# Stick-breaking values as plain fp32 matmuls on unsplit value weights and sums

**Trace summary.** How to read it: one execution, slowest core, us unless ns; L and a number is a source line. 1 busy time by engine, 2 the same in 40 slices (tenths; PEclk the granted TensorE clock), 3 DMA queues, 4 the chain that set the end, 5 groups by cost and what they waited for, 6 DMA issues and landing times. The chain is left out here.

```text
span 724.0 us, 9230 instructions; the slowest of 8 cores (697.9 to 724.0 us)
## 1 busy us (share of the span) xinstructions
PE 666.4 (92%) x3465; PEld 573.9 (79%) x3465; DVE 504.9 (70%) x683; ACT 351.0 (48%) x520; POOL 98.8 (14%) x91
## 2 busy tenths in 40 slices
PE   3999999999999999899899999299999899699994
PEld 3888788878888889798788898289989898588862
DVE  3875666686676746646666789389889954779866
ACT  5774655575666624433444650153343232656453
POOL 1000100000000010110100010032253536100000
PEclk9977888888899979899999999699999999599998
DMA  6866688968899973453611220768343310744583
GB/s 208 261 185 201 205 263 275 286 212 254 291 291 285 273 244 134 158 170 99 222 56 65 92 85 12 232 258 293 126 175 117 117 66 0 274 163 146 153 274 124
DMA packets 41883, 132.87 MB, mean 184 GB/s; under 512 B 4736, under 2 KB 11024, under 8 KB 41200
## 3 DMA queue, kind: packets, MB, share of 16 engines
q1 hardware_dynamic: 37664, 117.87, 50.6%
q0 software_dynamic: 4176, 14.43, 5.8%
HBM read 118.13 MB, written 14.16 MB: 183 GB/s over the span
## 5 line engine op out<-in xcount | busy, mean ns | idle before, releaser
L750 DVE TENSOR_TENSOR w_lo<-raw,w_hi 128x512 fp32r<-128x512 f32 x178 | 120.0, 691 | 65.9 <-ACT w_hi L597 61.8
L597 ACT ACTIVATE w_hi<-raw 128x512 fp32r<-128x512 f32 x178 | 109.1, 629 | 101.5 <-PE acc L994 47.0
L992 PE MATMUL acc<-y_hi,w_hi 128*128 128x512 f32 (+3 forms) x288 | 110.4, 383 | 11.0 <-DVE w_lo L750 11.0
L993 PE MATMUL acc<-y_lo,w_hi 128*128 128x512 f32 (+3 forms) x288 | 109.8, 381 | 0.0
L994 PE MATMUL acc<-y_hi,w_lo 128*128 128x512 f32 (+3 forms) x288 | 109.7, 381 | 0.0
L992 PEld LDWEIGHTS acc<-y_hi,w_hi 128*128 128x128 f32 x288 | 57.9, 201 | 20.8 <-DVE w_lo L750 11.0
L1000 PE MATMUL acc_own<-w_hi,own_hi 128*128 128x512 f32 x160 | 68.6, 429 | 0.9 <-DVE w_lo L750 0.6
L1472 PE MATMUL s_u<-s_w_hi,s_x_hi 128*128 128x512 f32 (+1 forms) x192 | 66.6, 347 | 0.9 <-DVE s_x_lo L1413 0.9
L1001 PE MATMUL acc_own<-w_lo,own_hi 128*128 128x512 f32 x160 | 67.2, 420 | 0.0
L1002 PE MATMUL acc_own<-w_hi,own_lo 128*128 128x512 f32 x160 | 67.2, 420 | 0.0
L1474 PE MATMUL s_u<-s_w_hi,s_x_lo 128*128 128x512 f32 (+1 forms) x192 | 66.5, 347 | 0.0
(11 more groups left out here) (266 smaller groups left out, 1419.3 us busy)
## 6 DMA issues: line engine op xcount, KB each, us to landing
raw<-in_w_own SPq DMA_DIRECT2D x54, 512.0 KB, 6.4
a_wo_raw<-in_w_out SPq DMA_DIRECT2D x32, 512.0 KB, 4.5
raw<-in_w_fold SPq DMA_DIRECT2D x16, 512.0 KB, 5.1
s_x_raw<-in_x_nat SPq DMA_DIRECT2D x16, 512.0 KB, 3.7
s_v_raw<-in_w_sbv SPq DMA_DIRECT2D x16, 512.0 KB, 5.0
left<-in_w_own SPq DMA_DIRECT2D x13, 512.0 KB, 6.6
share<-in_w_own SPq DMA_DIRECT2D x13, 512.0 KB, 5.9
folded<-fold_out POOLq DMA_DIRECT2D x8, 768.0 KB, 4.8
```

Of the source, the lines that this page charges most:

```text
L597: nc.scalar.activation(w_hi[r][:, 0:width], src[:, cols], ACT.Copy).then_inc(hi_made, 1)
L750: nc.vector.tensor_tensor(w_lo[r][:, 0:width], src[:, cols], w_hi[r][:, 0:width].bitcast(F32), ALU.subtract).then_inc(lo_made, 1)
L992: nc.tensor.matmul(out, w_hi[r][:, cols], y_hi[:, k, toks], start=k == 0, stop=False)
L993: nc.tensor.matmul(out, w_hi[r][:, cols], y_lo[:, k, toks], start=False, stop=False)
```

**Old kernel.**

| | before |
|---|---|
| time, median of 3 executions (lowest, highest) | 710.66 us (709.28, 781.09) |
| profiled execution: span of its slowest core | 724.0 us |
| spans of the 8 cores in it | 697.9 to 724.0 us |
| TensorE busy | 666.4 us (92%) |
| VectorE busy | 504.9 us (70%) |
| ScalarE busy | 351.0 us (48%) |
| GpSimd busy | 98.8 us (14%) |
| HBM traffic over the span | 183 GB/s |

**Computes.**

```python
h = rmsnorm(x, norm_g)
sb_q, sb_k, sb_v, sb_gate, ... = split(h @ w_in)
# per head, strictly causal
z = q . k * D ** -0.5
log_beta, log_1m_beta = log_sigmoid(z), log_sigmoid(-z)        # masked
w = exp(log_beta + (reverse cumsum of log_1m_beta) - log_1m_beta)
o_sb = w @ v                                # v = h @ W_v, this head's columns
o_sb = head_rmsnorm(o_sb) * silu(sb_gate)   # then w_out, residual, final norm
```

**Modification.** The value weights W_v are no longer split: `values` reads them as they were loaded, in float32. The sums are scaled once, by ScalarE, to float32, and are not split either. `values` makes one fp32 matmul of 128 columns per head and chunk where there were two fp32r ones of 256 and 128 columns. The result o takes 1024 columns of PSUM and not 2048; two further banks (`spare`) still serve the turns at the start. The weights' buffer is released by `values` and not by GpSimd's split. The result is copied out in two halves by ScalarE and VectorE, where one copied and the other then added. GpSimd's gate work no longer has its place between chunks.

```diff
--- before.py
+++ after.py
@@ -1255,23 +1255,21 @@
         v_raw = [sb(f"v_raw{r}", [P, SEQ]) for r in range(X_RAW)]
         x_hi = [sb(f"x_hi{r}", [P, SEQ], F32R) for r in two]
         x_lo = [sb(f"x_lo{r}", [P, SEQ], F32R) for r in two]
-        v = [sb(f"v{r}", [P, SB_HEADS, 2, P], F32R) for r in two]
-        u_hi = [sb(f"u_hi{r}", [P, SB_HEADS, P], F32R) for r in two]
-        u_lo = [sb(f"u_lo{r}", [P, SB_HEADS, P], F32R) for r in two]
+        u_out = [sb(f"u_out{r}", [P, SB_HEADS, P]) for r in two]
         g = sb("g", [P, KT])
         causal = sb("causal", [P, SEQ])
         u = [ps(f"u{r}", [P, SEQ]) for r in two]
-        o = ps("o", [P, SB_HEADS, 2, P])
-        banks = o[:].rearrange("p h e d -> p (h e d)")
-        tr = [banks[:, b * HALF:(b + 1) * HALF] for b in range(SB_HEADS * 2 * P // HALF)]
+        o = ps("o", [P, SEQ])
+        spare = ps("spare", [P, SEQ])
+        tr = [banks[:, b * HALF:(b + 1) * HALF] for banks in (o, spare) for b in two]
         g_in, causal_in = sm("g_in"), sm("causal_in")
         rows_in = [sm(f"rows_in{h}") for h in two]
         TR = len(tr)
         x_in = [sm(f"x_in{r}") for r in range(X_RAW)]
         v_in = [sm(f"v_in{r}") for r in range(X_RAW)]
         turned, w_hi_made, w_lo_made = sm("turned"), sm("w_hi_made"), sm("w_lo_made")
-        x_hi_made, x_lo_made, v_hi_made, v_lo_made = sm("x_hi_made"), sm("x_lo_made"), sm("v_hi_made"), sm("v_lo_made")
-        summed, u_hi_made, u_lo_made, valued, copied, added = sm("summed"), sm("u_hi_made"), sm("u_lo_made"), sm("valued"), sm("copied"), sm("added")
+        x_hi_made, x_lo_made = sm("x_hi_made"), sm("x_lo_made")
+        summed, u_scaled, valued, copied = sm("summed"), sm("u_scaled"), sm("valued"), [sm(f"copied{r}") for r in two]
         topk_step, marked, bias_made = sm("topk_step"), sm("marked"), sm("bias_made")
         block = ctx.enter_context(nc.Block())
 
@@ -1279,9 +1277,6 @@
 
             j, i0 = KEY_GROUPS[n]
             return j, range(i0, min(ST, (i0 // QUAD + 1) * QUAD))
-
-        def by_dim(sums):
-            return sums.rearrange("p (h d) -> p h d", d=P)
 
         def by_head(sums):
             return sums[:].rearrange("p (t h) -> p h t", h=SB_HEADS)
@@ -1297,7 +1292,7 @@
             for k in range(KT):
                 if k >= X_RAW:
                     sp.wait_ge(x_lo_made, k - X_RAW + 1)
-                    sp.wait_ge(v_lo_made, k - X_RAW + 1)
+                    sp.wait_ge(valued, k - X_RAW + 1)
                 if k:
                     sp.dma_start(x_raw[k % X_RAW][:], a["x_nat"][k]).then_inc(x_in[k % X_RAW], 16)
                 sp.dma_start(v_raw[k % X_RAW][:], a["w_sbv"][k]).then_inc(v_in[k % X_RAW], 16)
@@ -1321,19 +1316,13 @@
 
         @block.gpsimd
         def _(pool):
-            for k in range(KT):
-                pool.wait_ge(v_hi_made, k + 1)
-                nc.gpsimd.tensor_tensor(v[k % 2][:, :, 1, :], v_raw[k % X_RAW][:].rearrange("p (h d) -> p h d", d=P),
-                                        v[k % 2][:, :, 0, :].bitcast(F32), ALU.subtract).then_inc(v_lo_made, 1)
-                if k == GATES_AT:
-                    pool.wait_ge(gates.sigmoided, 1)
-                    nc.gpsimd.tensor_tensor(gates.silu[:], gates.silu[:], gates.gate[:], ALU.mult).then_inc(gates.gated, 1)
-                if k == GATES_AT + X_RAW + 1:
-                    pool.wait_ge(gates.gains_in, 16)
-                    pool.wait_ge(gates.gated, 1)
-                    nc.gpsimd.tensor_tensor(gates.silu[:], gates.silu[:], gates.gate[:], ALU.mult).then_inc(gates.gated, 1)
+            pool.wait_ge(gates.sigmoided, 1)
+            nc.gpsimd.tensor_tensor(gates.silu[:], gates.silu[:], gates.gate[:], ALU.mult).then_inc(gates.gated, 1)
+            pool.wait_ge(gates.gains_in, 16)
+            pool.wait_ge(gates.gated, 1)
+            nc.gpsimd.tensor_tensor(gates.silu[:], gates.silu[:], gates.gate[:], ALU.mult).then_inc(gates.gated, 1)
+            pool.wait_ge(gates.gated, 2)
             pool.wait_ge(sparse.k_rotated, 1)
-            pool.wait_ge(v_lo_made, KT)
             rotate_sparse_keys(pool, nc.gpsimd, sparse, 1)
             pool.wait_ge(sparse.k_rotated, 2)
 
@@ -1345,20 +1334,13 @@
                     act.wait_ge(summed, k - 1)
                 nc.scalar.activation(x_hi[k % 2][:], x_raw[k % X_RAW][:], ACT.Copy).then_inc(x_hi_made, 1)
 
-            def split_v(k):
-                act.wait_ge(v_in[k % X_RAW], 16 * (k // X_RAW + 1))
-                if k >= 2:
-                    act.wait_ge(valued, k - 1)
-                nc.scalar.activation(v[k % 2][:, :, 0, :], v_raw[k % X_RAW][:].rearrange("p (h d) -> p h d", d=P),
-                                     ACT.Copy).then_inc(v_hi_made, 1)
-
-            def split_sums(k):
+            def scale_sums(k):
                 act.wait_ge(summed, k + 1)
                 if k >= 2:
                     act.wait_ge(valued, k - 1)
                 if k == 0:
                     act.wait_ge(g_in, 16)
-                nc.scalar.activation(u_hi[k % 2][:], by_head(u[k % 2]), ACT.Copy, scale=g[:, k:k + 1]).then_inc(u_hi_made, 1)
+                nc.scalar.activation(u_out[k % 2][:], by_head(u[k % 2]), ACT.Copy, scale=g[:, k:k + 1]).then_inc(u_scaled, 1)
 
             for n in range(len(KEY_GROUPS)):
                 j, blocks = group(n)
@@ -1367,21 +1349,18 @@
                                      ACT.Copy, scale=rstd_col[:, j:j + 1]).then_inc(w_hi_made, 1)
                 if n == QUAD - 1:
                     split_x(0)
-            split_v(0)
             split_x(1)
-            split_v(1)
             for k in range(1, KT):
-                split_sums(k - 1)
+                scale_sums(k - 1)
                 if k + 1 < KT:
                     split_x(k + 1)
-                    split_v(k + 1)
                 if k == GATES_AT - 1:
                     act.wait_ge(gates.gate_in, 16)
                     nc.scalar.activation(gates.silu[:], gates.gate[:], ACT.Sigmoid).then_inc(gates.sigmoided, 1)
-            split_sums(KT - 1)
+            scale_sums(KT - 1)
             act.wait_ge(valued, KT)
             act.wait_ge(last_stored, 16)
-            nc.scalar.activation(by_dim(o_sb[:]), o[:, :, 0, :], ACT.Copy).then_inc(copied, 1)
+            nc.scalar.activation(o_sb[:, 0:HALF], o[:, 0:HALF], ACT.Copy).then_inc(copied[0], 1)
 
         @block.vector
         def _(dve):
@@ -1412,11 +1391,6 @@
                 dve.wait_ge(x_hi_made, k + 1)
                 nc.vector.tensor_tensor(x_lo[k % 2][:], x_raw[k % X_RAW][:], x_hi[k % 2][:].bitcast(F32),
                                         ALU.subtract).then_inc(x_lo_made, 1)
-
-            def split_sums(k):
-                dve.wait_ge(u_hi_made, k + 1)
-                nc.vector.scalar_tensor_tensor(u_lo[k % 2][:], by_head(u[k % 2]), g[:, k:k + 1], u_hi[k % 2][:].bitcast(F32),
-                                               ALU.mult, ALU.subtract).then_inc(u_lo_made, 1)
 
             for n in range(len(KEY_GROUPS)):
                 j, blocks = group(n)
@@ -1428,20 +1402,18 @@
                     split_chunk(0)
             split_chunk(1)
             for k in range(KT):
-                if k:
-                    split_sums(k - 1)
-                    if k + 1 < KT:
-                        split_chunk(k + 1)
+                if k and k + 1 < KT:
+                    split_chunk(k + 1)
                 rounds(LATE_BEFORE)
                 if k == KT - 4:
                     sparse_queries()
                 if k == KEYS_AT:
                     rotate_sparse_keys(dve, nc.vector, sparse, 0)
             mark()
-            split_sums(KT - 1)
-            dve.wait_ge(copied, 1)
-            nc.vector.tensor_tensor(by_dim(o_sb[:]), o[:, :, 1, :], by_dim(o_sb[:]), ALU.add).then_inc(added, 1)
-            dve.wait_ge(added, 1)
+            dve.wait_ge(valued, KT)
+            dve.wait_ge(last_stored, 16)
+            nc.vector.tensor_copy(o_sb[:, HALF:SEQ], o[:, HALF:SEQ]).then_inc(copied[1], 1)
+            dve.wait_ge(copied[1], 1)
             dve.wait_ge(bias_made, 1)
 
         @block.tensor
@@ -1460,7 +1432,7 @@
 
                 pe.wait_ge(x_lo_made, k + 1)
                 if k >= 2:
-                    pe.wait_ge(u_lo_made, k - 1)
+                    pe.wait_ge(u_scaled, k - 1)
                 for j in range(ST):
                     if k == 0:
                         pe.wait_ge(w_lo_made, max(n for n, of in enumerate(KEY_GROUPS) if of[0] == j) + 1)
@@ -1476,15 +1448,13 @@
 
             def values(k):
 
-                pe.wait_ge(u_lo_made, k + 1)
-                pe.wait_ge(v_lo_made, k + 1)
-                per_bank = HALF // (2 * P)
+                pe.wait_ge(u_scaled, k + 1)
+                pe.wait_ge(v_in[k % X_RAW], 16 * (k // X_RAW + 1))
                 for h in range(SB_HEADS):
 
-                    first, last = k == 0 and h % per_bank == 0, k == KT - 1 and h % per_bank == per_bank - 1
```

(6 more changed lines are left out.)

**Predicted.** TensorE was taken to bound the kernel where the change acts. Savings of 1.0 + 2 + 1.5 = 4.5 us, against 1 us for late loads, take off about 3.5 to 4 us: 707.0 us, between 702.5 and 712.5.

**Effect.** Faster: a run takes 1.2% less time than it did.

| | before | after |
|---|---|---|
| median of all executions of this comparison | 717.98 us (4) | 701.26 us (4) |
| lowest | 709.28 us | 699.58 us |
| ratio, undisturbed executions | | 0.9877, 95% interval 0.9853 to 0.9901 |
| profiled execution: its own time, span of its slowest core | span 724.0 us | 699.58 us, span 697.6 us |
| TensorE busy | 666.4 us | 637.5 us |

The medians hold executions in which one die ran at a lower clock, so the ratio, which leaves them out, is the number to use: 1.23% faster, some 8.7 us of 710 (7.0 to 10.4). The two spans differ by 26 us because the core shown before reached the stage 19 us later (first sums matmul at 475.0 us and at 456.4 us); on the four cores of before that were not late, the stage began at 448 to 456 us, and on all cores after at 447 to 456. So the part that the change touches is compared core by core, inside the stage.

What follows compares the result with a forecast made beforehand.

Steps and rivals of the forecast that it cites:

- The matmuls cost the same: Values passes: eight plain fp32 matmuls take 1.78 us a chunk against 1.84 for sixteen products, 1.0 us saved over 16 chunks.
- TensorE's waits in the stage: TensorE waits 2.5 us for the low sums, near the start and ahead of the last values; about 2 us go.
- That VectorE and GpSimd set no pace: In the stage, VectorE and GpSimd lose work, but their saving is worth only what it takes from TensorE's few waits.
- The end of the stage: Between the stage and TensorE's next work: of 2.9 us, two half copies side by side take some 0.7; 1.5 us go.
- Late loads: Loads of x, requested later: only after bursts of other loads (chunks 3 and 5) may one come late, 1 us in all.
- The slack of 2 us: Each x load: requested 8.5 us ahead of use, less 3.7 us load and about 2.3 for x's halves, leaves 2 us.
- way to a slower kernel: Loads of x take 6.5 us beside other cores' traffic, 13 chunks start 0.8 us late: 717 us; slower by over 2%: 0.03.

**Why the prediction was right in direction and too small.**

The prediction said faster by about 3.7 us, 707.0 us, in a range from 702.5 to 712.5. Measured were 701.26 us and a ratio of 0.9877 (0.9853 to 0.9901), 8.7 us: the direction was right, the gain more than twice the forecast, and the time 1.2 us below the range.

The main cause of the measured gain is that the two splits (of the value weights, by ScalarE and GpSimd, and of the sums, by VectorE) no longer hold TensorE up: three waits cost 3.9 of the 7.6 us that the parts add up to. The changed kernel with both splits made again, their results unused, and with the new matmuls kept, took 1.0013 (0.9986 to 1.0039) of the time before: the whole gain was gone, with a stage of 143.6 us and not 135.1. That is longer than the stage before the change (139.9 us), which fits with x arriving later now: ScalarE, which makes x's high half, stood idle for x's loads for 54.6 us of the changed kernel's stage on core 5, and not at all before.

- **The matmuls cost the same, 1.0 us less in all.** Right. The values of a chunk (TensorE's pass that applies the value weights) went from 1.84 to 1.76 us, 1.3 us over 16; the sums passes from 6.62 to 6.64 us, 0.3 us back.
- **TensorE's waits in the stage: 2 us go.** This step failed by its size. Three waits went, and by the passes that they lengthened they cost 3.9 us: 1.05 us in the chunk where GpSimd multiplies the gates (a pass of 2.89 us and not 1.84), 2.0 us in the chunk where VectorE rotates the sparse keys (8.64 and not 6.62, about 100 us into the stage and not near its start, as the prediction had it), 0.85 us ahead of the last values (2.69 and not 1.84). The first, for x's low half, was in the list of waits and was not counted. Behind the second the granted clock was 0.83 over 10 us on two of eight cores, whose stage took another 1.6 us (141.1 and not 139.5).
- **That VectorE and GpSimd set no pace, so their relief is worth only TensorE's few waits.** Right as bookkeeping, but it hid the cause. GpSimd's work made single VectorE operations three times as long: x's low half 4.02 us and not 1.21, a multiply for the sparse keys 3.38 and not 1.21. With the low sums alone left out of the kernel before, the stage fell from 139.5 to 136.7 us with both stretched operations still there; with GpSimd's low halves alone left out, the keys' multiply took 1.22 us on every core, and the 1.9 us wait there shrank to 0.3 us on seven cores and went on the eighth.
- **The end of the stage: 1.5 us.** Right, 1.6 us (the gap of TensorE went from 2.86 to 1.27 us, and was 2.86 again with the old copy put back).
- **No term for the clock.** Missed. Over the first 5 us of the last stage the granted clock was 0.50 (1.2 GHz) before on seven of eight cores, behind 2.86 us of idle time, and 0.90 to 1.00 (2.4 GHz for most or all of it) after, behind 1.27 us. To the first matmul of the output projection the stage took 19.3 us before and 18.1 after, 1.2 us gained. With the old copy alone put back it took 18.5 us on the mean of eight cores, so the longer gap explains a third; in the kernel before with GpSimd's low halves or with the low sums left out, which ends just the same, it took 18.73 and 18.85 us, from 18.1 to 19.3 by core. Why every core of before stood at 19.3 stays open.
- **Late loads cost 1 us, after the bursts.** About half of that: the changed kernel waits 0.2 to 1.2 us for x's low half on five of eight cores, and the mean stage is 0.55 us longer than the shortest. The slack of 2 us that the prediction gave each load is 2.5 by its own numbers (8.5 less 3.7 less 2.3), so its way to a slower kernel was priced too high as well. The strongest way to a slower kernel, every load late, did not come: x took 3.8 us to land, before 3.7. But the slack that the earlier loads had given was gone, and the splits would have needed it: put back one at a time under the new order of loads, the low sums lengthened the stage by 3.1 us and the split of the value weights by 3.9.

Sum of what was measured: 4.87 us in the stage, 1.59 in the gap, 1.18 behind it, 7.6 us; the interval of the measured gain is 7.0 to 10.4. The forecast of 3.7 us lacked above all 1.9 us of waits and the 1.2 us behind the gap.

**What to carry to other kernels.**

Before giving work of an engine off the critical path a price of nothing, look for single operations of its neighbour that take longer than the median of their own group, and see what ran on the other engine until one normal duration before their end: that names a wait that no list of waits puts down to its cause. When two engines' leftovers queue ahead of one deadline, their costs are not additive: either one removed may free nearly the whole wait. And loads released later may cost little by themselves (some 0.5 us here), yet use up the slack that made other waits cheap.

**What the runs showed of the hardware.**

- VectorE operations with two SBUF inputs stood still for as long as a GpSimd operation ran: ends 1.08 to 1.09 us behind GpSimd's in three kernels (4.02, 3.38 and 4.82 us in place of 1.21). VectorE's low sums, which read PSUM and SBUF, took 1.28 us, and the top-k rounds 1.21 to 1.23 us, beside GpSimd's work as well. A GpSimd multiply that began 0.15 us behind such a VectorE operation took 5.59 us and not 4.61.
- Eight plain fp32 matmuls of 128x128 with 128 columns took 1.76 us at a granted clock of 1.00; the sixteen fp32r ones that they replaced, of 256 and 128 columns, 1.84 us. Work of the splits around them aside, plain fp32 was no dearer than the three-product form at this shape.
- An idle time of 3.2 us in the stage (both splits put back, core 3) was followed by a values pass of 2.68 us and not 1.76, with a granted clock of 0.66 over it; on core 0 of the same run the same idle time was followed by 1.81 us at 1.00. Equal waits did not cost equal time.
